# Router product in four column groups with a folding product, and the experts' row gathers one pair further ahead

### What is the reference?

```python
y = jnp.concatenate([att, hm], axis=-1) @ w_out[l]
x = x + g1 * y
h2 = rmsnorm(x, ffn_norm_g[l]) * (1 + sc2) + sh2
x = x + g2 * grouped_moe(h2, router_w, router_b, w_gate_up[l], w_down[l])
...
def grouped_moe(h, router_w, router_b, w_gate_up, w_down):
    aff = jax.nn.sigmoid((xt @ router_w).astype(jnp.float32))     # 2048 tokens x 32 experts
    ...                                                           # best group of 8, best 2 experts in it
    order = jnp.argsort(e_flat)
    xs = xt[tok_s]                                                # rows gathered by expert
    gu = lax.ragged_dot(xs, w_gate_up, group_sizes)               # 2048 -> 2 x 512
    gt, up = jnp.split(gu, 2, axis=-1)
    ys = lax.ragged_dot(jax.nn.silu(gt) * up, w_down, group_sizes) * gate_s[:, None]
    out = jnp.zeros_like(xt).at[tok_s].add(ys)
```

### What does the change do?

The router's product exchanges its operands: a 32-column slice of router_w is stationary and the 128 tokens move. Chunk k of the contraction goes to column group k % 4, so that the accumulator holds four partial sums on partitions 0-31, 32-63, 64-95 and 96-127. ScalarE copies them to SBUF, and one product with `fold` (four stacked 32x32 identities) adds and turns them into 128 x 32 logits. In the experts' stage the gather of pair p+2 is issued during pair p, once the rows of pair p+1 are turned, and before the scatter of the tile before; the second gather is issued at the start. One semaphore counts all gathers, and the end waits for the total, which routing now computes.

```diff
--- before.py
+++ after.py
@@ -1476,6 +1476,8 @@
         hT=sb("h2T", [128, KD, 128])
         rw=sb("router_w", [128, KD, NE])
         ident=sb("ident", [128, 128])
+        parts=sb("logit_parts", [128, 128])
+        fold=sb("fold", [128, NE])
         ss=sb("ss", [128, 2])
         eps=sb("eps", [128, 1])
         ps=ctx.enter_context(nc.psum_tensor("op_ps", [128, 8, 512], F32))
@@ -1500,6 +1502,9 @@
         xn_stored=sem("xn_stored")
         h_turned=sem("h_turned")
         hT_copied=sem("hT_copied")
+        parts_ready=sem("logit_parts_ready")
+        parts_copied=sem("logit_parts_copied")
+        fold_made=sem("fold_made")
         logits_ready=sem("logits_ready")
         logits_copied=sem("logits_copied")
         x1_stored=sem("x1_stored")
@@ -1516,6 +1521,11 @@
         def _(pool):
             identity_tile(nc, pool, ident, made)
             pool.memset(eps[:], EPS).then_inc(made, 1)
+            pool.memset(fold[:], 0.0).then_inc(fold_made, 1)
+            for q in range(4):
+                pool.wait_ge(fold_made, q+1)
+                pool.affine_select(out=fold[:], in_=fold[:], compare_op=ALU.not_equal, fill=1.0, base=-NE*q,
+                        pattern=[[-1, NE]], channel_multiplier=1).then_inc(fold_made, 1)
         @block.sync
         def _(sp):
             sp.dma_start(rows[0:KD], norm_g.rearrange("l (k p) -> (l k) p", p=128)).then_inc(rows_loaded, 16)
@@ -1574,8 +1584,14 @@
                 pe.wait_ge(hT_copied, t*4+4+1)
                 pe.wait_ge(logits_copied, t+1)
                 for k in range(KD):
-                    m=nc.tensor.matmul(ps[:, LB, 0:NE], hT[:, k], rw[:, k], start=(k==0), stop=(k==KD-1))
-                m.then_inc(logits_ready, 1)
+                    q=k%4
+                    m=nc.tensor.matmul(ps[q*NE:(q+1)*NE, LB, 0:128], rw[:, k], hT[:, k], start=(k<4),
+                            stop=(k>=KD-4))
+                m.then_inc(parts_ready, 1)
+            def fold_logits(t):
+                pe.wait_ge(parts_copied, t+1)
+                nc.tensor.matmul(ps[:, LB, 256:256+NE], parts[:], fold[:], start=True, stop=True).then_inc(
+                        logits_ready, 1)
             def step(t, j, first=False, last=False):
                 y=lambda i: None if last else y_turn(t+1, 1-j, i)
                 h=lambda i: None if first else h_turn(t-1, 1-j, i)
@@ -1600,12 +1616,16 @@
                         y(3)
                         h(2)
                     if e==5: h(3)
-                    if e==6 and first: pe.wait_ge(rw_loaded, 16)
+                    if e==6 and first:
+                        pe.wait_ge(rw_loaded, 16)
+                        pe.wait_ge(fold_made, 5)
                     if e==6 and not first: router(t-1)
+                    if e==7 and not first: fold_logits(t-1)
             for i in range(4): y_turn(0, 0, i)
             paired(pe, step)
             for i in range(4): h_turn(TT-1, 1, i)
             router(TT-1)
+            fold_logits(TT-1)
         @block.scalar
         def _(act):
             nc.scalar.preload_act_table_set(LN_EXP)
@@ -1633,9 +1653,11 @@
                             scale=ffn_cols[:, k:k+1], bias=ffn_cols[:, KD+k:KD+k+1])
                 m.then_inc(hT_copied, 1)
             def logits_copy(t):
+                act.wait_ge(parts_ready, t+1)
+                nc.scalar.copy(parts[:], ps[:, LB, 0:128]).then_inc(parts_copied, 1)
                 act.wait_ge(logits_ready, t+2)
                 nc.scalar.copy(logits[:, bass.ds(t, 1), :].rearrange("p o e -> p (o e)"),
-                        ps[:, LB, 0:NE]).then_inc(logits_copied, 1)
+                        ps[:, LB, 256:256+NE]).then_inc(logits_copied, 1)
             def step(t, j, first=False, last=False):
                 y=lambda i: None if last else y_copy(t+1, 1-j, i)
                 h=lambda i: None if first else h_copy(t-1, 1-j, i)
@@ -1841,6 +1863,9 @@
             then(V.tensor_copy(tiles_used[:, 0:1], end[0:1, NE-1:NE]))
             then(V.tensor_scalar(tiles_used[:, 1:2], end[0:1, NE-1:NE], -1.0, None, ALU.add))
 
+            then(V.tensor_reduce(nt[0:1, 0:1], ti[:].rearrange("p (t d) -> p t d", d=2)[:, :, 0], AX.X, ALU.add))
+            then(V.tensor_scalar(tiles_used[:, 2:3], nt[0:1, 0:1], 16.0, 32.0, ALU.mult, ALU.add))
+
 def experts(nc, xn, ffn_cols, mod, w_gate_up, w_down, slots, entries, slot_table, tile_expert, new_expert, tiles_used,
         x1):
 
@@ -1888,7 +1913,7 @@
         wd_used=sem("wd_used")
         idx_ready=sem("idx_ready")
         pool_waited=sem("pool_waited")
-        x_loaded=[sem(f"x_loaded{j}") for j in range(2)]
+        x_loaded=sem("x_loaded")
         x_turned_act=sem("x_turned_act")
         x_turned_dve=sem("x_turned_dve")
         xT_act=sem("xT_act")
@@ -1966,7 +1991,7 @@
                 pool.wait_ge(idx_ready, p+1)
                 pool.sem_inc(pool_waited, 1)
                 pool.indirect_dma_start(out=xg[:, j], out_offset=None, in_=xn,
-                        in_offset=bass.IndirectOffsetOnAxis(ap=ic[:, j:j+1], axis=0)).then_inc(x_loaded[j], 16)
+                        in_offset=bass.IndirectOffsetOnAxis(ap=ic[:, j:j+1], axis=0)).then_inc(x_loaded, 16)
             def scatter_add(t):
                 pool.wait_ge(y_ready, t*2+2+1)
                 pool.sem_inc(pool_waited, 1)
@@ -1976,14 +2001,19 @@
                 pool.indirect_dma_start(out=x1h, out_offset=bass.IndirectOffsetOnAxis(ap=hc[:], axis=0), in_=yo[:],
                         in_offset=None, compute_op=ALU.add).then_inc(y_stored, 16)
             gather(0, 0)
+            pool.wait_ge(x_loaded, 16)
+            gather(1, 1)
             pool.wait_ge(halves_ready, 1)
             def step(t, d, g):
                 if d%2==0:
-                    pool.wait_ge(x_turned_dve, t+2)
-                    gather(g*2+(d//2+1), (d//2+1)%2)
+                    pool.wait_ge(x_turned_dve, t+4)
+                    gather(g*2+(d//2+2), (d//2)%2)
                 if d: scatter_add(t-1)
             def last(used, final):
                 scatter_add(final)
+                pool.wait_ge(x_loaded, pool.value_load(tiles_used[0:1, 2:3], min_val=16*(S//TS+2),
+                        max_val=16*(MT//2+3)))
+                pool.sem_inc(pool_waited, 1)
                 pool.wait_ge(y_stored, used*16)
                 pool.sem_inc(pool_waited, 1)
             tiles(pool, step, last)
@@ -1994,7 +2024,7 @@
             pe.sem_inc(wd_used, KF)
             pe.sem_inc(act_turned, 1)
             def turn_x(t, j, loads):
-                pe.wait_ge(x_loaded[j], loads)
+                pe.wait_ge(x_loaded, loads)
                 for i in range(4):
                     pe.wait_ge((xT_act, xT_dve)[i%2], t)
                     for q in range(4):
@@ -2034,8 +2064,7 @@
             def step(t, d, g):
                 if d==0: turn_x(0, 0, 16)
                 gate_up(t, (d//2)%2, d%2)
-                if d==0: turn_x(2, 1, 16)
-                elif d%2==0: turn_x(t+2, (d//2+1)%2, g*16+32)
+                if d%2==0: turn_x(t+2, (d//2+1)%2, g*32+(d//2*16+32))
                 if d: down(t-1)
                 turn_a(t)
             tiles(pe, step, lambda used, final: down(final))
@@ -2166,7 +2195,7 @@
         tile_expert = sb("tile_expert", [1, MT_ALL], I32)
         new_expert = sb("new_expert", [1, MT_ALL], I32)
         ffn_cols = sb("ffn_cols", [128, 2 * KD])
-        tiles_used = sb("tiles_used", [1, 2], I32)
+        tiles_used = sb("tiles_used", [1, 3], I32)
         out_projection(nc, y, x, mod, w_out, ffn_norm_g, router_w, x1, xn, ffn_cols, logits)
         routing(nc, logits, router_b, slot_table, slots, entries, tile_expert, new_expert, tiles_used)
         experts(nc, xn, ffn_cols, mod, w_gate_up, w_down, slots, entries, slot_table, tile_expert,
```

### What does the profiler show before the change?

How to read it: one execution, slowest core, us unless ns; L and a number is a source line. 1 busy time by engine, 2 the same in 40 slices (tenths; PEclk the granted TensorE clock), 3 DMA queues, 4 the chain that set the end, 5 groups by cost and what they waited for, 6 DMA issues and landing times. The chain is left out here.

```text
span 6621.9 us, 71759 instructions
## 1 busy us (share of the span) xinstructions
PE 5992.2 (90%) x23443; PEld 2962.1 (45%) x23443; DVE 2238.9 (34%) x5039; ACT 1186.4 (18%) x2702; POOL 1077.5 (16%) x1004
## 2 busy tenths in 40 slices
PE   7995999999999899999679999992999999999992
PEld 2553555555554466666554455441333333333331
DVE  0301666867787344434450110112111111111112
ACT  0402111111111133223441111110011011010102
POOL 0000000000000688898000000002101101010100
PEclk9996999999999999999789999995999999999996
DMA  6512333233322222222252111113867566787666
GB/s 249 176 58 82 123 115 122 85 122 107 115 93 95 99 87 87 85 88 80 94 199 108 63 76 63 63 57 112 309 219 264 188 221 242 287 314 281 241 241 260
DMA packets 310674, 988.43 MB, mean 149 GB/s; under 512 B 31016, under 2 KB 132686, under 8 KB 259422
## 3 DMA queue, kind: packets, MB, share of 16 engines
q1 hardware_dynamic: 267696, 822.78, 34.0%
q0 software_dynamic: 38512, 155.44, 8.3%
q10 hardware_dynamic: 4160, 6.91, 0.3%
HBM read 824.87 MB, written 160.19 MB: 149 GB/s over the span
## 5 line engine op out<-in xcount | busy, mean ns | idle before, releaser
L1010 PE MATMUL idx_ps<-idx_w_in_ring,idx_hT_tiles 128*128 128x440 f32 x3584 | 1347.2, 535 | 0.8 <-DMA idx_hT_tiles<-h_tiles 0.8
L2015 PE MATMUL ex_ps<-ex_w_gate_up,ex_xT 128*64 128x512 f32 x5248 | 1148.6, 595 | 17.9 <-DMA ex_w_gate_up<-in_w_gate_up_dram 15.7
L1010 PEld LDWEIGHTS idx_ps<-idx_w_in_ring,idx_hT_tiles 128*128 128x128 f32 x3584 | 674.5, 190 | 661.5 <-issue 659.4
L1589 PE MATMUL op_ps<-op_w_out,op_yT 128*128 128x512 f32 x2048 | 905.9, 598 | 9.4 <-issue 7.1
L2015 PEld LDWEIGHTS ex_ps<-ex_w_gate_up,ex_xT 128*64 128x64 f32 x5248 | 371.5, 137 | 736.1 <-issue 713.2
L1099 DVE TENSOR_SCALAR_CACHE_REDUCE idx_equal<-idx_isc,idx_threshold_bits 128x384 bf16<-128x384 f32 (+13 forms) x434 | 642.0, 1479 | 15.5
L1589 PEld LDWEIGHTS op_ps<-op_w_out,op_yT 128*128 128x128 f32 x2048 | 385.4, 192 | 461.3 <-issue 458.8
L2031 PE MATMUL ex_ps<-ex_w_down,ex_actT 128*64 128x512 f32 x2624 | 585.2, 599 | 3.2 <-issue 3.2
L2086 DVE TENSOR_TENSOR ex_gate_sig<-ex_ps,ex_sigmoid 128x256 f32<-128x256 f32 x82 | 34.8, 425 | 1091.0 <-ACT ex_sigmoid L2056 1091.0
L1231 POOL TENSOR_SCALAR att_ada_w_ring<-att_ada_w_ring,silu_c 128x512 f32<-128x512 f32 x256 | 397.5, 1561 | 36.6 <-DMA att_ada_w_ring<-in_ada_w_dram 32.3
L312 PE MATMUL in_acc<-in_w_in_ring,in_hT 128*128 128x420 f32 x1024 | 366.1, 519 | 3.0 <-DMA in_w_in_ring<-in_w_in_dram 3.0
(11 more groups left out here) (313 smaller groups left out, 5184.6 us busy)
## 6 DMA issues: line engine op xcount, KB each, us to landing
ex_w_gate_up<-in_w_gate_up_dram SPq DMA_DIRECT2D x256, 1024.0 KB, 15.1
ex_w_down<-in_w_down_dram SPq DMA_DIRECT2D x128, 1024.0 KB, 6.9
idx_hT_tiles<-h_tiles SPq DMA_DIRECT2D x114, 1024.0 KB, 5.3
att_ada_w_ring<-in_ada_w_dram POOLq DMA_DIRECT2D x128, 512.0 KB, 3.9
mod_ada_w_ring<-in_ada_w_dram SPq DMA_DIRECT2D x8, 4096.0 KB, 24.5
idx_w_in_ring<-in_w_in_dram SPq DMA_DIRECT2D x7, 3520.0 KB, 15.0
z<-idx_z_stage SPq DMA_DIRECT2D x112, 220.0 KB, 5.2
in_w_in_ring<-in_x_dram SPq DMA_DIRECT2D x16, 1024.0 KB, 7.9
```

What stands on the lines that cost most here:

```text
L1010: t=nc.tensor.matmul(ps[:, Z_BANK+j, 0:ZN2], hT[:, j, k], wz[:, cb%2, k], start=(k==0), stop=(k==KD-1))
L1589: m=nc.tensor.matmul(ps[:, n], yT[:, j, k], w[:, k, n*512:(n+1)*512], start=(k==0), stop=(k==KD-1))
L2015: m=nc.tensor.matmul(ps[g*64:(g+1)*64, GU].rearrange("p (u c) -> p u c", u=2), xT[:, j, k, h*64:(h+1)*64], w[:, :, g], start=(k==0), stop= ...
```

### How long did it take before?

| | |
|---|---|
| median of three runs | 6619.02 us (6616.2 to 6629.25) |
| the profiled execution | 6623.97 us, span 6621.9 us |
| TensorE matmuls busy | 5992.2 us, 90% of the span |
| VectorE / ScalarE / GpSimd busy | 34% / 18% / 16% |
| mean rate of the DMA engines | 149 GB/s |
| output projection on TensorE | about 3430 to 4480 us of the span |
| experts' stage on TensorE | about 4600 to 6480 us of the span |

### Did it help?

New time over old: 0.986, so faster.

The changed kernel took 6528.22 us (median of 4 runs, 6526.84 to 6538.78), the kernel before 6623.82 us beside it (6616.2 to 6629.25). The ratio is 0.986, with a 95% interval of 0.9843 to 0.9877. 95.6 us are gone.

What follows compares the result with a forecast made beforehand. The prediction took TensorE to bound both changed stages, the output projection and the experts; 35 us from the router's product and 35 us from the gathers made 70 us off, 6549 us, range 6528 to 6585.

Steps and rivals of the forecast that it cites:

- both mechanisms: Output projection: router product in side-by-side column groups, 35 us off; experts' stage: earlier gathers remove TensorE's waits, 35 us off.
- The router's product: Output projection: four column groups side by side, 1.65 instead of 3.87 us a tile including the fold, 35 us off.
- the forecast 35: Output projection: the router product's saving, 2.2 us x 16 tiles = 35 us.
- The copy on ScalarE: Output projection: ScalarE's extra copy falls under the last eight matmuls and costs nothing.
- The gathers: Experts' stage: 17 waits for rows, 44.9 us, go; 10 us come back as waits for weights; 35 us off.
- The lead time: Experts' stage: gathers left some 14 us before rows are wanted; two more tiles, about 44 us, remove the waits.
- The rivals: Groups don't overlap (fold +6 us), early gather delays y, down product waits about 2 us per pair: 6664 us; slower 0.02.
- Routing: Routing, between output projection and experts: its two small operations cost under 1 us.

### Why was the prediction right, and which of its sizes were off?

The main cause of the measured 95.6 us is that TensorE, which bounds both changed stages, lost work in one and waits in the other. In the output projection the router's product now runs in four column groups side by side, 1.01 us a tile instead of 3.49, and the stage went from 1037.3 to 992.4 us, 45 us less. In the experts 17 waits for gathered rows, 44.9 us, are gone, and the stage went from 1908.8 to 1868.7 us, 40 us less. With the router's part alone the kernel took 6586.01 us and the first stage had its 992.5 us; with the gathers alone it took 6573.81 us and the experts' stage had 1862.6 us. The prediction named both mechanisms and put 35 us on each, 70 us together, 6549 us. The direction held, but the size did not: both terms were too small, by 10 and 5 us, and about 11 us more went outside the two stages. The measured 6528.22 us lies 0.22 us inside the lower end of the range, 6528 us, and two of the four executions lay below that end (6526.84 and 6527.23 us). That it fell inside is luck.

**The router's product.** The prediction took from the gate-up product that column groups run side by side, and estimated 1.3 us a tile plus 0.35 us for the fold in place of 3.87 us. In the timeline the product occupies 1.01 us and the fold 0.14 us, and another 0.20 us goes where the column groups begin and end (the two neighbouring stretches of the w_out product are 0.10 us longer each), 1.35 us in place of 3.49: 2.14 us a tile. The 3.87 us was a mean over 16 tiles, the last of which took 7.04 us at the lower clock level. With everything in one column group the product went back to 3.6 us and the stage to 1039.5 us, which shows that the overlap is the cause. The Trainium skill, TensorEngine Tiling (Array Packing), section Performance Considerations, names just this step: for 32 streamed columns, exchange the operands and use four column tiles. The trace agrees: the exchanged product took 3.6 us in one group and 1.01 us in four. The same page of the Trainium skill says in its section Key Properties that a change of tiling mode drains the engine; the 0.20 us a tile fit that, though no run takes them apart from the rest.

**The term that was missing.** The product's own saving is 15 x 2.14 = 32.1 us, and 4.1 us at the last tile, which ran at the lower clock level (from the product's start to the copy of the logits 7.07 us before, 2.99 us after): 36 us, near the forecast 35. The other 8.5 us were clock. In 5 of 14 tile periods of the kernel before, the 4 us behind the router's product ran at a mean granted clock of 0.58, with no idle time ahead of it, and the tile took 63.71 instead of 62.01 us. None of the four kernels whose router product moves 128 columns and loads 32 shows it, not even the one in which that product lasted 3.6 us. 32.1 + 4.1 + 8.5 = 44.7 us of the 45. The prediction priced the product by its own duration and put nothing on what came behind it. The stage's mean clock could hardly have told: it was 0.97 before and is 0.98 after, and most of what is missing lies at the two ends of the stage.

**The copy on ScalarE.** ScalarE's extra copy of the partial sums was said to cost nothing. That held but for 0.4 us, for which TensorE waited at the last tile.

**The gathers.** The prediction put 44.9 us of waits for rows at stake and let 10 us come back as waits for weights. All 17 waits went; 12.6 us came back (w_gate_up 15.7 to 26.1 us, w_down 0 to 2.2 us). That is 32 us, and 40 were measured. The difference is again mostly clock. Behind 8 of the 17 waits the transposes ran slower, at the most at half speed, as in this timeline and windows view of the kernel before (a pair with a wait, then one without):

```profile
6375.00 3.67 PE L2001 MATMUL ex_ps<-ex_ident,ex_x 128*128 128x128 f32 x16 [4.76 <-DMA ex_x<-x_normed,ex_pair_idx]
6378.60 8.05 PE L2031 MATMUL ex_ps<-ex_w_down,ex_actT 128*64 128x512 f32 x32
...
6421.96 1.97 PE L2001 MATMUL ex_ps<-ex_ident,ex_x 128*128 128x128 f32 x16
6423.86 7.09 PE L2031 MATMUL ex_ps<-ex_w_down,ex_actT 128*64 128x512 f32 x32
...
6375.00:6379.00 4.00, 4.00 (x18) 3.56 (x20) 1.66 (x5) 2.65 (x8) 0.00 (x0) 0.50 1.03 413
6422.00:6426.00 4.00, 4.00 (x28) 2.46 (x28) 3.40 (x10) 3.29 (x9) 0.00 (x0) 1.00 0.00 0
```

Behind 4.76 us of idling the granted clock was 0.50 for 4 us, and transposes and down product took 2.66 us more than in a tile without a wait. Over the stage the transposes lost 94.8 - 84.3 = 10.5 us of busy time and the down product 3.8, while the gate-up product's busy time grew by 7.5 us: in the changed kernel the clock fell inside it, right behind waits for w_gate_up of 2.5 to 2.8 us. -44.9 + 12.6 - 10.5 - 3.8 + 7.5 = -39.1 us, against 40.1 measured. The Trainium skill, TensorE: Matmul & The Clock Gate, section Part 1, says that the throttled clock is the default and activity releases it; the 0.50 behind the idle time agrees. Behind the other nine waits the transposes kept their 1.97 us, and the five falls in the output projection had no idle time ahead of them.

**The lead time.** The prediction said that a gather left some 14 us before its rows were wanted. At the 17 waits it was 7.4 to 8.7 us, because the scatter's y and the scatter itself came first, and TensorE waited where a gather took longer than that to land (10.1 us in the median). Two more tiles were to add 44 us to the 14, 58 us together; the changed kernel has 40.7 us for most pairs, since a pair's gather leaves only once the rows of the pair before it are turned, and the pairs follow each other every 44.3 us. The conclusion held all the same. With the gather moved behind the scatter again, but still for the pair after the next, it left 29.7 us ahead and no wait came back: the kernel took 6517.9 us.

**The rivals.** The prediction's way to a slower kernel was that the column groups might not overlap and that y would be held up by the gather ahead of it, so that the down product waited about 2 us per pair. Neither came about: the down product waited 5.5 us in all, 3.2 us before. Each changed part alone was faster by its whole interval (ratios 0.9907 to 0.9957 and 0.9896 to 0.9945).

**Routing.** Its two added operations were put at under 1 us. From the output projection to the first product of the experts it took 122.8 and 123.2 us in the two kernels without them and 123.4 to 125.6 us in the four with them and the second early gather, so the term is small, and no run shows it more closely.

**What stays open.** In the profiled executions 13 us of the 97 lie ahead of the output projection, in code that did not change. Over six traces that stage started anywhere from 3422.9 to 3449.4 us, and the lower TensorE's granted clock between 2208 us and that start, the later it came: 0.95 for 3422.9 us, 0.94 for the changed kernel, 0.93 for the kernel before, 0.92 for 3449.4 us. With the router's part alone or the gathers alone it started later than in the kernel before. The two earliest starts are those of the two kernels that have both parts, and each kernel has only one trace. So it is argued, not shown, that this clock varies from run to run and is no effect of the change. If so, the change itself is worth some 84 us, which is a ratio of 0.987 and inside the interval. The two parts alone don't settle it: against the 6623.1 us beside them they saved 37.1 and 49.3 us by the medians, 86 us together, and by the ratios (0.9932 and 0.992) 98 us. Open too is why the clock fell behind the old router product: the exchange changed both the moving columns and the weight loads, and no run changes one alone.

### What carries over to other kernels?

Sixteen products with 128 stationary and 32 moving columns took 3.49 us here, nearly as long as sixteen with 32 stationary and 128 moving columns in one column group (3.61 us). So for a product with few moving columns, exchange the operands, deal the chunks of the contraction out to the four column groups, and add the partial sums with one product: here that took 1.35 us, about two fifths. Price such a product, or a wait of TensorE, with what follows it as well: here the work behind 5 of the narrow products and behind 8 of the 17 waits ran at the lower clock. For an indirect gather, set the time from its issue to the use of its rows against its time to land before anything is moved; once the lead was over three times the median time to land here (29.7 us against 8.5), it no longer mattered for the waits on which side of the scatter it stood.

### What did the hardware show that was not expected?

TensorE's granted clock fell without any idle time: behind 3.65 us of products with 32 moving columns it was 0.58 for 4 us, 5 times in 14 tile periods, in both kernels that have this product. With one column group the product was as long (3.68 us) but moved 128 columns and loaded 32 columns of weights instead of 128, and no such loss appeared in any period. No run tells the two apart.
